# ScalarE, GpSimd and VectorE work moved in order at two places of a two-block kernel: the first attention step and the last expert groups

## The diff under test

ScalarE: the high part of the slab rq 0 goes ahead of the logarithm; those of rq 1 and 2 go from ahead of the first attention exponentials to behind them, beside rq 3. SyncE: the loads of the four slabs pin0 0 to 3 go from behind the last group's loads to ahead of the gates of group 30 (`GROUPS - 2`). ScalarE: their high parts go from behind group 31 to behind group 30; GpSimd's low parts of them follow the high parts as before. VectorE: the addition of the two row sums goes from behind the low parts of group 31 to ahead of that group's gates.

```diff
@@ sync
             for g in range(2, GROUPS):
+                if g == GROUPS - 2:
+                    for s in range(SLAB_AT["pin0"], SLAB_AT["pin0"] + RING):
+                        load_slab(a["w2"], s, s - N_FIRST - KEYS)
                 if g > 2:
                     sp.wait_ge(p_y, 4 * (g - 2))
                 load_gates(g)
...
-            for s in range(SLAB_AT["pin0"], SLAB_AT["pin0"] + RING):
-                load_slab(a["w2"], s, s - N_FIRST - KEYS)
             sp.wait_ge(p_yd, 1)
@@ scalar
             take_values(0)
+            slab_high(SLAB_AT["rq"])
             act.wait_ge(s_f, 1)
             act.activation(cum, cum, ACT.Ln).then_inc(s_g, 1)
-            slab_high(SLAB_AT["rq"])
             for t in range(1, TT):
                 take_values(t)
...
-            for r in (1, 2):
-                slab_high(SLAB_AT["rq"] + r)
...
             exps(0)
-            slab_high(SLAB_AT["rq"] + 3)
+            for r in (1, 2, 3):
+                slab_high(SLAB_AT["rq"] + r)
@@ scalar, expert groups
                     act.activation(row_w, row_hid, ACT.Gelu).then_inc(p_gx, 1)
-            for r in range(RING):
-                slab_high(SLAB_AT["pin0"] + r)
+                if g == GROUPS - 2:
+                    for r in range(RING):
+                        slab_high(SLAB_AT["pin0"] + r)
@@ vector, expert groups
             for g in range(GROUPS):
+                if g == GROUPS - 1:
+                    dve.wait_ge(r_use, 2 * SLOTS)
+                    dve.tensor_tensor(y_sum[0], y_sum[0], y_sum[1], ALU.add).then_inc(r_use, 1)
                 if g > 1:
                     apply_gates(g)
...
-            dve.wait_ge(r_use, 2 * SLOTS)
-            dve.tensor_tensor(y_sum[0], y_sum[0], y_sum[1], ALU.add).then_inc(r_use, 1)
             dve.wait_ge(r_kept, 32)
```

## What the kernel has to compute

```python
# first block: attention beside a gated recurrence, then 16384 experts
def token_mix(a, ...):
    proj = jnp.einsum('btd,dc->btc', a, w_in)
    aq, ak, av, rq, rf, ri, rg = jnp.split(proj, SPLIT_POINTS, axis=-1)
    att = diff_attention(aq, ak, av, ...)      # softmax(p0) - lam * softmax(p1)
    rec = hgrn2(rq, rf, ri, rg, lb, norm_w)    # g = log(f); cumulative sum of g per chunk
    return jnp.einsum('btc,cd->btd', jnp.concatenate([att, rec], -1), w_out)

def peer_ffn(h, w_query, subkeys, u_table, v_table):
    ...                                        # experts (16 of 16384 for each of 8 heads), gates
    hid = gelu(einsum('nkd,nd->nk', u_table[experts], xb)) * gates
    return einsum('nk,nkd->nd', hid, v_table[experts])

# second block begins with
def pool_mixer(xn, w_in, w_grp, scale, w_out):
    u, z = jnp.split(xn @ w_in, 2, axis=-1)    # w_in arrives as the "pin0" slabs
    ...
```

## Baseline

| | |
|---|---|
| time, median of 3 | 3110.32 us |
| profiled execution: its own time, its span | 3109.06 us, 3107.2 us |
| TensorE (PE) busy | 3065.9 us, 99% of the span |
| VectorE (DVE) busy | 2043.6 us, 66% |
| ScalarE (ACT) busy | 1165.9 us, 38% |
| GpSimd (POOL) busy | 746.7 us, 24% |
| chain that ended last | PE 92%, DVE 3%, DMA 2%, issue 2%, ACT 1% |
| waits of TensorE from 105 to 160 us | 4.0 us (for VectorE's weights, L2608), 1.3 us (for GpSimd's low part, L928) |
| waits of TensorE from 1540 to 1660 us | 2.4 us (for VectorE's low parts, L2948), 0.9 us (for the added sums, L2982) |

### Its profile

One profiled execution on the slowest core, in us unless ns is written; L12 is line 12 of the kernel. 1 busy time (PEld: TensorE's weight loads), 2 busy tenths in 40 slices (PEclk: granted clock), 3 DMA queues, 4 the chain that ended last, 5 costly groups with the idle time before them and its releaser, 6 DMA issues.

```text
span 3107.2 us, 44137 instructions
## 1 busy us (share of the span) xinstructions
PE 3065.9 (99%) x16765; PEld 2710.7 (87%) x16765; DVE 2043.6 (66%) x3453; ACT 1165.9 (38%) x1668; POOL 746.7 (24%) x419
## 2 busy tenths in 40 slices
PE   8999999999999999999999999999999999999998
PEld 7788889999999999999988888888887877788887
DVE  6685548998999779888876665444444354446663
ACT  4443334444555433333333223332324344423322
POOL 2301434433333334444320002000003421240000
PEclk9999999999999999999999999999999999999999
DMA  5201336589999999999923323333322311133322
GB/s 166 86 28 38 99 129 204 170 271 347 351 352 358 352 377 393 377 365 382 375 66 99 96 89 101 95 95 97 99 95 92 94 45 39 48 95 95 95 88 95
DMA packets 182286, 538.95 MB, mean 173 GB/s; under 512 B 17537, under 2 KB 59777, under 8 KB 181505
## 3 DMA queue, kind: packets, MB, share of 16 engines
q1 hardware_dynamic: 127040, 376.58, 36.4%
q0 software_dynamic: 36864, 134.23, 11.4%
q10 hardware_dynamic: 18240, 26.26, 2.5%
HBM read 481.92 MB, written 52.69 MB: 172 GB/s over the span
## 4 chain that ended last, share of the span: by engine, by line
PE 92%; DVE 3%; DMA 2%; issue 2%; ACT 1%; POOL 0%; ACTq 0%; DVEq 0%; POOLq 0%; SPq 0%
PE ring_banks L309 25%; PE ring_banks L311 24%; PE ring_banks L310 24%; PE work_banks L309 3%; PE work_banks L310 3%; PE work_banks L311 3%; PE work_banks L1464 2%; PE ring_banks L1626 1%; PE work_banks L1595 1%; DMA slot<-u 1%; PE work_banks L1598 1%; PE ring_banks L1300 1%; PE work_banks L1613 1%; DVE vlo L2948 0%; PE work_banks L1246 0%
## 5 line engine op out<-in xcount | busy, mean ns | idle before, releaser
L309 PE MATMUL ring_banks<-xx,wlo 128*128 128x512 f32 (+2 forms) x2704 | 1000.6, 370 | 4.5 <-DVE wlo L2326 2.2
L311 PE MATMUL ring_banks<-xx,whi 128*128 128x512 f32 (+2 forms) x2704 | 991.8, 367 | 0.0
L310 PE MATMUL ring_banks<-xx,whi 128*128 128x512 f32 (+2 forms) x2256 | 819.8, 363 | 0.0
L1738 ACT ACTIVATE whi<-slot 128x1024 fp32r<-128x1024 f32 x427 | 451.5, 1059 | 892.1 <-DMA slot<-w 568.7
L928 POOL TENSOR_TENSOR wlo<-slot,whi 128x1024 fp32r<-128x1024 f32 x155 | 380.9, 2464 | 1410.3 <-ACT whi L1738 1381.2
L309 PEld LDWEIGHTS ring_banks<-xx,wlo 128*128 128x128 f32 x2704 | 509.2, 188 | 68.9 <-DVE wlo L2326 2.0
L311 PEld LDWEIGHTS ring_banks<-xx,whi 128*128 128x128 f32 x2704 | 508.8, 188 | 63.4
L310 PEld LDWEIGHTS ring_banks<-xx,whi 128*128 128x128 f32 x2256 | 424.7, 188 | 46.8 <-issue 0.2
L2326 DVE TENSOR_TENSOR wlo<-slot,whi 128x1024 fp32r<-128x1024 f32 x272 | 332.0, 1223 | 175.0 <-ACT whi L1738 164.8
L2120 ACT ACTIVATE vhi<-v 128x1024 fp32r<-128x1024 f32 x128 | 135.5, 1062 | 321.8 <-DMA v<-v 320.9
L950 POOL DMA_INDIRECT v_row<-v,row_numbers x128 | 190.4, 1488 | 248.5 <-DVE row_sum L2897 206.9
(11 more groups left out here) (513 smaller groups left out, 4918.8 us busy)
## 6 DMA issues: line engine op xcount, KB each, us to landing
slot<-w SPq DMA_DIRECT2D x301, 512.0 KB, 3.5
slot<-u SPq DMA_DIRECT2D x128, 512.0 KB, 4.9
v<-v SPq DMA_DIRECT2D x128, 512.0 KB, 8.0
gates<-stage SPq DMA_DIRECT2D x47, 512.0 KB, 8.7
early<-early ACTq DMA_DIRECT2D x120, 192.0 KB, 5.5
gbuf<-gates SPq DMA_DIRECT2D x30, 768.0 KB, 9.1
ge<-early SPq DMA_DIRECT2D x30, 768.0 KB, 12.6
hT<-xT SPq DMA_DIRECT2D x8, 256.0 KB, 7.1
```

Source lines behind the costliest of these rows:

```text
L309: pe.matmul(out, w[1], x[0], start=start, stop=False)
L310: pe.matmul(out, w[0], x[1], start=False, stop=False)
L311: return pe.matmul(out, w[0], x[0], start=False, stop=stop)
L1738: act.activation(whi[s % RING], slot[s % RING], ACT.Copy).then_inc(whr, 1)
```

## Forecast, written ahead of the run

TensorE, busy 99% of the span, was taken as the bound, with only its waits to win. 4 us won at the attention and 2 us lost at the experts gave 3108 us, between 3101 and 3115.

## Timing with the edit

The edit hardly moved the run time (+0.26%).

The changed kernel takes 3117.84 us (median of 9 runs, 3116.64 to 3121.51) against 3110.32 us (median of 9, 3107.09 to 3113.18). The ratio is 1.0026, with a 95% interval of 1.0017 to 1.0035: slower by about 8 us (7.5 us between the medians). The profiled execution has a span of 3115.4 us against 3107.2 us.

What follows compares the result with a forecast made beforehand.

Steps and rivals of the forecast that it cites:

- Only TensorE's few waits can be won: Whole kernel: TensorE is busy 99% of the span, so only its few waits and their cost in clock can be won.
- The first step's waits of 1.3 and 4.0 us go: First attention step: weights ready before the filler ends; with about 3 us of clock loss, up to 8 us won.
- Part of the wait comes back at the second step; 4 us won: Second attention step: three splits beside VectorE's scan, maximum and weights bring back part of wait and clock; 4 us won.
- The transfers arrive about 5 us later: Experts' end: the slabs' 2.1 MB enter already full queues, so groups 30 and 31 arrive about 5 us later.
- The chain bears the same 6.6 us of contention; a wait of about 5 us, net 2 us lost: Last expert groups: VectorE's chain starts 5 us late with 6.6 us contention; wait about 5 us instead of 2.4.
- the way to the other side: Transfer delay passed on whole: 7.5 us wait before last group, lower clock, first step wins 1 us; 3116 us; slower at 0.16.
- The sums' wait of 0.9 us: Experts' end: TensorE's 0.9 us wait for the sums can go, part of 3.3 us with the 2.4 us wait.
- Low clock behind the wait: Last expert group: only in the 3116 us case, TensorE runs at the lower clock after standing 7.5 us.

## Review

### Why the prediction was wrong

The forecast was 3108 us, 4 us won at the attention and 2 us lost at the experts; the measured time is 3117.84 us, outside the range of 3101 to 3115. Neither of the two sizes held: the 4 us did not come, and the experts' end lost about 6.5 us.

The main cause of the loss is a wait of 8.4 us, instead of 2.4 us, in which TensorE stands ahead of the last expert group. It waits there for a chain of VectorE work, from the low parts of group 30 to those of group 31. Call "room" the time from the start of that chain to the moment at which TensorE is ready for group 31. The room fell from 23.5 to 18.3 us, because the 2.1 MB of the four early pin0 slabs went ahead of the group's own data in full queues. The chain was 26.5 us long, because GpSimd's low parts of those four slabs (its splits) ran beside it. With the splits alone taken off GpSimd the chain was 17.8 us long, the wait vanished and the kernel took 3106.12 us (3110.79 us for the kernel before, measured beside it). With the early transfers alone cut to an eighth the room was 24.2 us, the wait 0.43 us and the time 3108.15 us; the splits of that run held VectorE up 2.05 us less than the true ones, so by estimate the wait would have been some 2.5 us, no more than before. So it takes the two together.

Against the kernel before, 5.2 of the 6.0 us of added wait are lost room. The chain is only 0.9 us longer, because the splits stood beside it before too: three row sums held up add 2.1 us and the moved addition 1.2 us, while 2.5 us in which VectorE waited for the data of group 31 are gone.

- "Only TensorE's few waits can be won": held. At the experts' end 6.0 us of wait came, the sums' 0.9 us went and the lower clock cost some 1.2 us, together about the 6.5 us that this stretch lost.
- "The first step's waits of 1.3 and 4.0 us go": held in the main. The 4.0 us went, of the 1.3 us a wait of 0.7 us for ScalarE stayed; the step's transposes came 5 us earlier. The 4.09 us of VectorE that the forecast put down to three splits of GpSimd were only in part theirs: the operation began at 118.24 us, 0.1 us into the last split, and ended at 122.33 us, behind a memset of GpSimd that ran from 120.44 to 122.23 us.
- "Part of the wait comes back at the second step; 4 us won": the mechanism held, the size did not; this term failed. All of it came back. VectorE's operations of the second step were held up one after the other (128x2: 0.17 to 1.57 us; 128x272: 0.36 to 1.85 and 0.50 to 2.45 us), the scan went from 4.55 to 6.37 us, TensorE waited 6.05 us and then ran at the lower clock (0.50 granted) as before. With only the attention part of the change in the kernel the time was 3110.81 against 3110.79 us. The forecast counted half of 8 us as won; the trace before had operations of 0.17, 0.36 and 0.50 us at the second step, each of which could wait for a split of 2.4 us.
- "The transfers arrive about 5 us later": held, with 5.2 us less room.
- "The chain bears the same 6.6 us of contention; a wait of about 5 us, net 2 us lost": this step failed, in its size. The wait was 8.4 us. Contention was 8.8 us, since the three row sums were held up too (3.68 to 5.82 us) beside the low parts (4.63 to 11.25 us); the forecast put the rows' 2.1 us at nothing. And the wait was guessed, not summed: a room of 23.5 less 5 us, and a chain of 18 plus 6.6 us, give about 6 us from rows that were there, and 8.2 us with the rows' 2.1 us. The stronger case was written down as the way to the other side (7.5 us of wait, lower clock, 3116 us) and should have been the forecast; the measured time lies above that too.
- The sums' wait of 0.9 us went, as forecast; the addition itself then stood in the chain with 1.23 us.
- Low clock behind the wait: expected only for the worse case; granted 0.71 from 1582 to 1588 us. The first output column of the last group took 3.5 us (1582.49 to 1586.02) against 2.3 us before, without the 0.9 us of its wait.

The two engines hold each other up operation by operation. Beside the splits the 128x2 scaling in SBUF took 1.57 us instead of 0.17 us, and the 128x1 product of two SBUF inputs ended (126.46 us) as the third split ended (126.44 us). The maximum, which reads PSUM, was not held up (0.69 us beside the splits, 0.70 us without), nor was the 128x2 reciprocal (0.17 us). This agrees with what the Trainium skill states ("SBUF — State Buffer", section "SBUF: two separate sides"): the port pair that VectorE and GpSimd share is an exclusive lock, held for a whole instruction by whichever starts first; a VectorE operation needs it in a two-port mode or, against a GpSimd operation that reads SBUF, with two SBUF inputs. Whether the 128x2 scaling ran in a two-port mode no run here shows.

Of the 8.2 us between the two profiled spans some 1.2 us need not come from the change: they arose between 266 and 296 us, a stretch that took 25.1 to 30.0 us in four executions with the same instructions up to there, by the clock that was granted (last section). Why the clock differs stays open.

### What to carry to other kernels

Moving work off one wait moves its contention to whatever runs beside it next: follow the moved instructions to their new neighbours, and price each short VectorE operation there at up to a whole GpSimd instruction (here a maximum read from PSUM and a reciprocal went free). Where a prefetch goes ahead of data in full queues, and a chain behind that data has slack, sum chain and room in full before judging: two causes that fit the slack one by one may not fit it together. GpSimd work that must be done near a tight VectorE chain may be better on an idle ScalarE, as far as its function allows; here four plain copies there (not the true low parts) took 3.91 us and cost no wait.

### What the runs showed of the hardware that was not expected

A VectorE operation can wait through more than one GpSimd instruction. With two of the attention's splits moved one step later, a scaling of 128x2 elements took 3.58 us, through the rest of a split and a memset of 1.81 us that followed at once. The scaling of 128x144 in the kernel before (4.09 us) did the same, beside this memset:

```profile
120.44 1.79 POOL L959 MEMSET raw<- 128x2048 f32 x1
```

Between back-to-back splits, in contrast, VectorE's low parts, which read two tensors, got their turn each time (four low parts in 11.25 us beside four splits in 13.15 us in the changed kernel).

The granted clock near 270 us differs between executions with the same instructions up to there and no wait of TensorE: the first fence is the changed kernel, the second the kernel with the attention part alone.

```profile
270.00:274.00 4.00, 4.00 (x26) 4.00 (x26) 0.70 (x4) 1.48 (x3) 1.83 (x1) 0.67 0.00 0
```

```profile
270.00:274.00 4.00, 4.00 (x37) 4.00 (x37) 1.37 (x7) 1.21 (x3) 0.20 (x1) 1.00 0.00 0
```

Two more kernels with the same instructions up to there, one with the pin0 splits taken off GpSimd and one with the early loads cut short, had 0.78 and 0.73 from 270 to 274 us. The 200 matmuls from the 1500th on took 30.0 us in the changed kernel, 25.1 us with the attention part alone, and 28.4 and 30.0 us in these two; in the kernel before they took 28.4 us. So a difference of up to 4.9 us between single executions can come from there, and only medians of several runs tell at this size.
